# Where the first column sums of the attention branch's mean square stand in TensorE's order

### What does this kernel compute?

```python
def rmsnorm(x, g):
    xf = x.astype(jnp.float32)
    y = xf * lax.rsqrt(jnp.mean(xf * xf, axis=-1, keepdims=True) + EPS)
    return (y * g.astype(jnp.float32)).astype(x.dtype)

def second_block(x, ...):
    for l in range(DEPTH):
        h = rmsnorm(x, norm1[l])
        p = h @ w_in[l]
        ...
        y_f = fourier_mix(u, w_fourier[l], b_fourier[l])
        ...
        y_a = windowed_gqa(q, k, v, sink[l])
        mix = jnp.concatenate([rmsnorm(y_f, g_fourier_out[l]), rmsnorm(y_a, g_attn_out[l])], axis=-1)
        x = x + mix @ w_o[l]
        ...
    return x
```

### What was edited?

The first call of `mean` for the attention branch, on the sum of the first three tiles of squares, leaves the generator `fourier`, where it ran as a unit behind an attention step, and is put after the attention and after the spreading of the Fourier branch's inverse norm (`yf_bc`), directly ahead of the second call. Two empty or now empty units fall away with it. No matmul is added or dropped.

```diff
@@ -979,9 +979,6 @@
                 pe.wait_ge(S("y_sq"), 4 * l + 4)
                 mean(("y_ms", l), 0, [y_squares[0], y_squares[3]], lambda k: None)
                 yield
-                yield
-                mean(("ya_ms", l), 0, ya_squares[0:1], after("ya_sum", 2 * l + 1), last=False)
-                yield
 
             def memory(l, half, t):
 
@@ -1132,6 +1129,7 @@
 
                 pe.wait_ge(S("yf_inv"), l + 1)
                 spread(("yf_bc", l), rtok, 0)
+                mean(("ya_ms", l), 0, ya_squares[0:1], after("ya_sum", 2 * l + 1), last=False)
                 mean(("ya_ms", l), 0, ya_squares[3:4], after("ya_sq", 4 * l + 3), first=False)
                 for n in range(KD // 2):
                     c = c0 + 8 + n
```

### What does the profiler show before the change?

How to read it: one execution, slowest core, us unless ns; L and a number is a source line. 1 busy time by engine, 2 the same in 40 slices (tenths; PEclk the granted TensorE clock), 3 DMA queues, 4 the chain that set the end, 5 groups by cost and what they waited for, 6 DMA issues and landing times.

```text
span 1662.0 us, 25270 instructions
## 1 busy us (share of the span) xinstructions
PE 1605.6 (97%) x9346; PEld 1326.0 (80%) x9346; DVE 875.2 (53%) x1584; ACT 770.8 (46%) x1280; POOL 845.0 (51%) x622
## 2 busy tenths in 40 slices
PE   7999999999999999999999999999999999999999
PEld 6876678787667778777998899887877799889987
DVE  6427574402766367666764056624666676316640
ACT  4445552534545254556553155432555655225531
POOL 3533306442430434526874598545353786469843
PEclk9999999999999989999999999999998999999999
DMA  7322114222210322113222332233221232232232
GB/s 274 108 77 72 58 33 146 81 98 77 73 58 26 115 75 80 57 52 102 102 93 71 119 110 101 83 120 113 73 78 48 80 102 93 90 108 101 101 102 88
DMA packets 27171, 151.26 MB, mean 91 GB/s; under 512 B 3920, under 2 KB 4176, under 8 KB 13200
## 3 DMA queue, kind: packets, MB, share of 16 engines
q1 hardware_dynamic: 23968, 142.78, 25.5%
q10 hardware_dynamic: 3120, 7.36, 1.2%
HBM read 143.18 MB, written 2.10 MB: 87 GB/s over the span
## 4 chain that ended last, share of the span: by engine, by line
PE 54%; issue 26%; POOL 15%; ACT 1%; DVE 1%; DMA 1%; POOLq 0%; ACTq 0%; SPq 0%; DVEq 0%
PE ring L668 32%; POOL w_lo L648 13%; PE scores L668 13%; PE outs L668 5%; DMA xt<-in_x 1%; PE outs L740 1%; POOL w_fold L637 1%; PE scores L720 1%; ACT w_hi L1259 1%; PE ring L720 1%; POOL quarters_l L604 1%; PE ring L749 0%; PE scores L749 0%; PE ring L763 0%; DVE xt L1994 0%
## 5 line engine op out<-in xcount | busy, mean ns | idle before, releaser
L648 POOL TENSOR_TENSOR w_lo<-w_stage,w_hi 128x258 fp32r<-128x258 f32 (+5 forms) x460 | 580.5, 1294 | 770.7 <-ACT w_hi L1259 569.1
L668 PE MATMUL ring<-xh,w_lo 128*128 128x512 f32 x976 | 389.2, 399 | 25.9 <-DVE w_lo L1754 10.9
L668 PE MATMUL ring<-xh,w_hi 128*128 128x512 f32 x976 | 381.7, 391 | 0.0
L668 PE MATMUL ring<-xl,w_hi 128*128 128x512 f32 x976 | 381.6, 391 | 0.0
L668 PEld LDWEIGHTS ring<-xh,w_lo 128*128 128x128 f32 x976 | 184.1, 189 | 75.8 <-issue 18.4
L668 PEld LDWEIGHTS ring<-xh,w_hi 128*128 128x128 f32 x976 | 184.0, 189 | 39.6
L668 PEld LDWEIGHTS ring<-xl,w_hi 128*128 128x128 f32 x976 | 184.4, 189 | 35.9 <-issue 0.5
L1639 ACT ACTIVATE w_hi<-w_stage 128x1408 fp32r<-128x1408 f32 (+1 forms) x54 | 86.3, 1598 | 157.8 <-PE ring L668 82.1
L1259 ACT ACTIVATE w_hi<-w_stage 128x2064 fp32r<-128x2064 f32 (+2 forms) x83 | 123.7, 1505 | 73.9 <-PE ring L668 63.7
L604 POOL TENSOR_TENSOR quarters_l<-w_stage,quarters_h 128x2048 fp32r<-128x2048 f32 x18 | 83.5, 4637 | 17.1 <-ACT quarters_h L1646 17.1
L2179 DVE TENSOR_TENSOR xt<-xt,ring 128x512 f32<-128x512 f32 x32 | 22.0, 687 | 127.6 <-PE ring L668 127.6
(11 more groups left out here) (372 smaller groups left out, 3580.4 us busy)
## 6 DMA issues: line engine op xcount, KB each, us to landing
w_stage<-in_mixed SPq DMA_DIRECT2D x62, 1032.0 KB, 4.8
w_stage<-in_up SPq DMA_DIRECT2D x44, 1024.0 KB, 4.9
w_stage<-in_down SPq DMA_DIRECT2D x32, 704.0 KB, 4.1
xt<-in_x ACTq DMA_DIRECT2D x4, 512.0 KB, 11.7
g<-q SPq DMA_DIRECT2D x16, 128.0 KB, 2.3
out_t<-xt ACTq DMA_DIRECT2D x8, 256.0 KB, 2.1
mem_f<-in_mem SPq DMA_DIRECT2D x1, 1024.0 KB, 9.9
bias_r<-in_relb SPq DMA_DIRECT2D x1, 1024.0 KB, 17.7
```

Of the source, the lines that this page charges most:

```text
L648: ins = nc.gpsimd.tensor_tensor(w_lo[:, slot, cols], source[:, cols], w_hi[:, slot, cols].bitcast(F32), ALU.subtract)
L668: ins = nc.tensor.matmul(o, lhs, rhs, start=start, stop=stop, skip_group_check=True)
```

### How fast was the old version?

| | before |
|---|---|
| median of 3 runs | 1662.71 us |
| lowest to highest | 1659.85 to 1665.12 us |
| profiled execution, its own time | 1663.77 us |
| profiled execution, span | 1662.0 us |
| mean granted TensorE clock | 0.986 |
| PE busy | 1605.6 us (97%) |
| PEld busy | 1326.0 us (80%) |
| DVE busy | 875.2 us (53%) |
| ACT busy | 770.8 us (46%) |
| POOL busy | 845.0 us (51%) |

### What was predicted before the run?

TensorE, busy 97% of the span, was taken to sit in a latency chain at the end of the second block's attentions; 3.5 to 4.9 us over two layers plus 1 us for clock gave 1657.3 us, range 1652.5 to 1661.5.

### Did it help?

Change in run time: -0.63%.

The changed kernel took 1651.42 us (median of 4 executions, 1650.63 to 1652.40), the kernel before beside it 1662.79 us (4 executions): a ratio of 0.9937, interval 0.9920 to 0.9953, 0.6% faster. Ten further executions of the changed kernel gave a median of 1652.95 us and a ratio of 0.9949 (0.9934 to 0.9963). One thing has to be known to read these numbers: TensorE's mean granted clock differs from execution to execution, and the time goes with it. In 83 further executions the kernel before took 1655.65 to 1665.86 us (mean 1661.43) at mean clocks of 0.992 to 0.982 (mean 0.9873); a straight line through them falls by 1.01 us for each 0.001 of clock. The 14 executions of the changed kernel had a mean of 1652.66 us at 0.9910.

The account below looks back on a forecast made before the run.

Parts of the forecast that it names:

- 2.43 us per layer leave the chain, 4.9 us in all: End of the second block's attention: last row-sum spread starts at transposes' end, 2.43 us earlier per layer; sum 3.5 to 4.9 us.
- The moved sums are free at their new place: The moved column sums cost 1.05 us where TensorE already waited 1.27 us for the square and the mix's low part.
- In layer 1 the sums might run at half clock and return 1.38 us: Layer 1, new place: sums may run slowly at clock 0.50, 1.38 us come back and 1.05 us of 2.43 us remain.
- the upper end of the sum, 4.9 us: Top of the 3.5 to 4.9 us gain expected over both layers, without layer 1's 1.38 us coming back.
- 1 us for the clock, in the output products alone: Output products: a shorter sparse stretch may give back some 1.2 GHz time reaching into them, estimated at 1 us.
- the clock's term: The estimated 1 us from less 1.2 GHz time in the output products.
- The range ended at 1652.5 us: Whole kernel: time predicted between 1652.5 and 1661.5 us, around 1657.3 us.
- Back-to-back sums keep the clock low and the kernel becomes slower, 1668 us: Output products, both layers: adjacent one-column matmul runs hold 1.2 GHz several microseconds longer, about 1668 us; chance of slower 0.05.

### Why was the prediction right in its direction and too small?

The main cause of the gain is that TensorE no longer spends 2.43 us per layer, ahead of the last spreading of the row sums, in the wait for VectorE's sum of squares and in the column sums behind it; with them went a low clock in the small matmuls that follow. With only the wait put back, the sums staying at their new place, the kernel took 1658.06 us instead of 1652.95 us, 2.8 us of it on the chain of the two layers and the rest at a lower clock. The gain of 8.8 us between the means (83 executions before, 14 after) has two parts: 5.0 us at an equal granted clock (4.7 us where executions of both kernels had the same clock) and 3.8 us from a mean clock of 0.9910 instead of 0.9873. The second part is worked out from how the time of the kernel before goes with its clock.

- *2.43 us per layer leave the chain, 4.9 us in all: right.* At equal granted clock the executions of the two kernels differ by 4.7 to 5.0 us. In the trace the spread of the row sums follows the transposes at once in both layers, where it came 2.43 us behind them.
- *The moved sums are free at their new place: right.* They take 0.95 us there. With the sums at their old place and the clock at full speed (the kernel before with its wait filled by five matmuls) TensorE waited 0.97 us at this place for the square; with the sums there it still waits 0.15 us. They stand in time that was waited out anyway.
- *In layer 1 the sums might run at half clock and return 1.38 us: it did not come.* The second sums took 1.05 us and not 1.87 us, since the clock fell later, with the first output products. So the upper end of the sum, 4.9 us, was the right one.
- *1 us for the clock, in the output products alone: the term that was mis-sized.* It measured 3.8 us in the means. The traces show where it lies. From the end of the transposes to the first output product the time fell from 8.53 to 4.76 us in layer 0 and from 8.32 to 4.75 us in layer 1; beyond the 2.43 us of the wait and the sums that is 1.34 and 1.14 us, 2.5 us in all, which stand mostly in small matmuls that ran at low clock (in layer 0 the spread 1.45 us, then 1.09 us; the values product 1.50 us, then 0.88 us). The output products and all that follows them gave 0.2 us in layer 0 and 1.0 us in layer 1, about what the term had put on them: the changed kernel was ahead by 5.27 us at the first of them in layer 0 and by 5.47 us some 35 us ahead of the end of layer 1's attention, by 12.16 us at the first of them in layer 1 and by 13.2 us at the end. The step that failed left the small matmuls on the chain out of the clock's term.
- *What the low clock in the small matmuls hangs on.* It stood in both layers of both traces of the kernel before and in none of the other eight traces (the spread took 1.24 to 1.60 us, in the others 1.09 us), and it took the wait and the sums together. Filling the wait with five matmuls, which delays nothing, took the 8.53 us to 7.20 us and 2.9 us off the mean time. With the sums left in place but taken over other data that lie ready, so that nothing was waited for, the spread took 1.09 us (1656.41 us for the kernel). With the wait put back bare and the sums moved away, it took 1.09 us too, so five matmuls in that wait had nothing to give back there (1658.94 us). Why the two together are needed is not settled. How much of each mean clock is a draw at the earlier place is not either: it stood at 0.89 in both layers of both traces of the kernel before and at 1.00 in those of the changed kernel, although nothing of the change has run ahead of it in layer 0.
- *Part of the clock's gain was given back.* In layer 0 the output products are now so fast that they wait for VectorE's low part of the mix, 0.84, 0.20 and 0.19 us by the timeline of the changed kernel, where the kernel before waited 0.19 us at one of the three:

```profile
728.97 0.50 PE L668 MATMUL ring<-mix_h,w_lo 128*128 128x512 f32 x1 [0.84 <-DVE mix_l L2040]
...
730.84 0.50 PE L668 MATMUL ring<-mix_h,w_lo 128*128 128x512 f32 x1 [0.20 <-DVE mix_l L2040]
...
732.69 0.50 PE L668 MATMUL ring<-mix_h,w_lo 128*128 128x512 f32 x1 [0.19 <-DVE mix_l L2040]
```

- *The range ended at 1652.5 us and the first median was 1651.42 us.* Ten further executions had a median of 1652.95 us. The first four drew a slightly higher clock (mean 0.9918 against 0.9907); the four of the kernel before beside them, at 1662.79 us, lay 1.3 us over the median of its 83, 1661.48 us. The range had no room for such a draw on top of the clock's own term.
- *Back-to-back sums keep the clock low and the kernel becomes slower, 1668 us: did not happen.* No execution of the changed kernel was above 1657.11 us.

### What carries over to other kernels?

Where an in-order engine stands on a latency chain, put first what has its inputs, and move a product that waits for another engine into a wait that exists further on; count the wait and the work it drags along, here 1.48 us and 0.95 us twice. An idle time of TensorE can cost more than its length: here a wait of 1.48 us with one-column matmuls behind it was followed by small matmuls at low clock, a wait of 1.39 us without them was not. So look for half-speed instructions behind it, the small ones on the chain included, before you put a price on the clock. Where the granted clock differs between executions, compare times at equal clock, or take many of them: here the same kernel spread over 10 us. In two single traces, look first for places that the change cannot have touched.

### What did the runs show of the hardware that was not expected?

The same program of the kernel before took 1655.65 to 1665.86 us in 83 executions, in step with its mean granted clock. The same wait of 1.9 to 2.0 us for VectorE in layer 0, some 35 us ahead of the change, was followed by a fall to 0.50 of full speed in six of ten traces and by none in four, with the same instructions ahead of it; between the two kernels' traces that alone was 3.1 us. The Trainium skill, "TensorE: Matmul & The Clock Gate", section "What's actually happening", says that the gate's timing runs free of the kernel's start and that the number of slow matmuls therefore varies from run to run. These traces agree in that the number varies; the gate's timing itself shows in none of them.

A mean clock lower by 0.001 is 0.001 x 1661 x 2 = 3.3 us at half speed, and the executions of the kernel before show 1.01 us of time for it. The same page of the Trainium skill, section "Terms", puts the penalty at the throttled time times one minus the ratio, as an estimate by it 1.66 us. The measurement decides, and about 0.6 of that was lost here.
